# Layer 1's hidden rows and sliding-attention outputs kept in SBUF between matrix stages

## What was changed

The two round trips through DRAM are taken out. In swa, VectorE writes the normalised tile straight to the place in `region` where out1 reads it (`y_home`, k-tile 2g + chunk, columns 1 to 128), and `yt` and its store are gone. The two edge columns (0 and 129) still pass through `yt_edge`, since they have another partition layout, and four DMAs per group still move them, now to `region` in place of `scratch_y`. out1 starts with `resident=True`: no load, no wait. In up1 VectorE writes the product of gate and value to `hid[:, f, :]`, tile f of the first 22x128 columns of `region`; there are no `up_out` tiles, no wait for a store, and GpSimd issues nothing. down1 is `resident` too. Nothing else is edited, and the values are the same.

```diff
@@ gemm_stage @@
-        if load is not None:
+        if load is not None or resident:
             a_hi, a_lo = view(0, kt), view(0 if whole_f32 else kt * T, kt)
...
         if ffn:
-            TO = ffn[1].shape[1]
+            TO = OWN
             cv = [sb(f"{name}_conv{r}", [P, TO]) for r in range(4)]
-
-            out = [sb(f"{name}_out{r}", [P, TO]) for r in range(2)]
+            hid = net.region[:, 0:FT * TO].rearrange("p (k t) -> p k t", k=FT)
...
-                            if f >= 2:
-                                dve.wait_ge(stored[f % 2], base[f % 2] + 16 * (f // 2))
-                            dve.tensor_tensor(out[f % 2][:], cv[(b - 1) % 4][:], cv[b % 4][:], ALU.mult).then_inc(out_ready, 1)
+                            dve.tensor_tensor(hid[:, f, :], cv[(b - 1) % 4][:], cv[b % 4][:], ALU.mult).then_inc(out_ready, 1)
...
-                if ffn:
-                    for f in range(NB // 2):
-                        pool.wait_ge(out_ready, f + 1)
-                        pool.dma_start(ffn[1][f * P:(f + 1) * P, :], out[f % 2][:]).then_inc(stored[f % 2], 16)
@@ attention_stage @@
-        yt = two("yt", [P, CHUNKS, OWN if banded else QT])
+        yt = [] if banded else two("yt", [P, CHUNKS, QT])
+        y_home = net.region[:, 0:KD * EDGED].rearrange("p (k t) -> p k t", k=KD) if banded else None
...
-                        rows = y_d[g * 2 * P:(g + 1) * 2 * P, :]
-                        sp.dma_start(rows[:, 1:1 + OWN].rearrange("(c p) t -> p c t", c=2), yt[r][:]).then_inc(stored[r], 16)
                         for h in range(2):
                             for c in range(2):
                                 e = 4 * h + 2 * c
-                                sp.dma_start(rows[(2 * c + h) * HEAD:(2 * c + h + 1) * HEAD, 0:EDGED:OWN + 1], yte[r][:, e:e + 2],
-                                             allow_slow_non_contiguous=True)\
+                                sp.dma_start(y_home[halves[h], 2 * g + c, 0:EDGED:OWN + 1], yte[r][:, e:e + 2], allow_slow_non_contiguous=True)\
                                   .then_inc(stored[r], 16)
...
-                                            (slice(0, P), P, yt[w["r"]][:, w["chunk"], t:t + P]))
+                                            (slice(0, P), P, y_home[:, 2 * w["g"] + w["chunk"], 1:1 + OWN] if banded else yt[w["r"]][:, w["chunk"], t:t + P]))
@@ trunk @@
-            gemm_stage(nc, net, "out1", S_EDGED, net.w_o1, **own, load=net.y1_d, after=(net.w_up1, KD),
+            gemm_stage(nc, net, "out1", S_EDGED, net.w_o1, **own, resident=True, after=(net.w_up1, KD),
...
-            gemm_stage(nc, net, "up1", S_EDGED, net.w_up1, **own, norm=(1, 1, edged_ends, False), ffn=(1, net.hid1_d), after=(net.w_dn1, FT // 2))
-            gemm_stage(nc, net, "down1", S_OWN, net.w_dn1, kt=FT, kc=FT // 2, **own, load=net.hid1_d, hidden=True,
+            gemm_stage(nc, net, "up1", S_EDGED, net.w_up1, **own, norm=(1, 1, edged_ends, False), ffn=(1,), after=(net.w_dn1, FT // 2))
+            gemm_stage(nc, net, "down1", S_OWN, net.w_dn1, kt=FT, kc=FT // 2, **own, resident=True,
```

More of the change, by code:

```diff
@@ L209, in gemm_stage @@
                norm=None, next_x=None, load=None, plain=None, ffn=None, close=None,
-               exact=lambda b: False, exact_h=None, ring=None, after=None, started=True, hidden=False, derive=False):
+               exact=lambda b: False, exact_h=None, ring=None, after=None, started=True, hidden=False, derive=False, resident=False):
     NSEG = len(segs)
@@ L315, in gemm_stage @@
         stored, base = net.stored, [16 * n for n in net.stores]
-        for n in range(NB if plain else NB // 2 if ffn else 0):
-            net.stores[n % (4 if plain else 2)] += 1
+        for n in range(NB if plain else 0):
+            net.stores[n % 4] += 1
         part_in = [sem(f"part_in{r}") for r in range(PARTS if load is not None else 0)]
@@ L934, in attention_stage @@
         SPLITS = 6
-        N_ST = 5 if banded else 1
+        N_ST = 4 if banded else 1
         TURNS = 7
```

## The computation

```python
hl = modulate(rmsnorm(xl, g_mix_pre[1]), m_l[0], m_l[1])
yc, yl = mixer_swa(hc, hl, w_in_c, swa_sink, cos, sin, False)    # sliding attention, 16 heads of 64, 4 key/value groups
xl = xl + m_l[2] * rmsnorm(yl @ w_out[1], g_mix_post[1])
hl = modulate(rmsnorm(xl, g_ffn_pre[1]), m_l[3], m_l[4])
xl = xl + m_l[5] * rmsnorm(conv_ffn(hl, w_up[1], conv_w[1], conv_b[1], w_down[1]), g_ffn_post[1])

def conv_ffn(h, w_up, conv_w, conv_b, w_down):                   # D_FF = 2816
    u = h @ w_up                                                 # (tokens, 5632)
    u = convolution of width 3 over the tokens, per column, + conv_b
    gate, val = jnp.split(u, 2, axis=-1)
    return (jax.nn.silu(gate) * val) @ w_down
```

## The kernel as it stood

| | |
|---|---|
| Median of 3 timed runs | 1611.5 us (1611.25 to 1612.37) |
| Time of the profiled execution | 1606.0 us |
| Span of its slowest core (core 6) | 1603.9 us; the others 1599.0 to 1602.7 |
| TensorE busy, core 6 | 1375.3 us, 86% of the span |
| VectorE, ScalarE, GpSimd busy | 796.0, 627.6, 292.5 us |
| HBM read and written | 242.08 and 24.72 MB, 166 GB/s over the span |
| swa stage | 1338.4 to 1424.3 us of the span |
| out1, first to last product | 1428.3 to 1444.6 us |
| up1, first to last product | 1457.8 to 1539.2 us |
| down1, first to last product | 1553.1 to 1595.0 us |

### Its profile

How to read it: one execution, slowest core, us unless ns; L and a number is a source line. 1 busy time by engine, 2 the same in 40 slices (tenths; PEclk the granted TensorE clock), 3 DMA queues, 4 the chain that set the end, 5 groups by cost and what they waited for, 6 DMA issues and landing times. The chain is left out here.

```text
span 1603.9 us, 25259 instructions; the slowest of 8 cores (1599.0 to 1603.9 us)
## 1 busy us (share of the span) xinstructions
PE 1375.3 (86%) x9964; PEld 1234.0 (77%) x9964; DVE 796.0 (50%) x1520; ACT 627.6 (39%) x1157; POOL 292.5 (18%) x342
## 2 busy tenths in 40 slices
PE   3899999978997488669789999999998984977968
PEld 1799888866663265469789999999998883767967
DVE  1576632225542856646764454565337553734421
ACT  1574421235552542254553333344444432523310
POOL 0221100121100203112320111112324042401100
PEclk9899999989996699879899999999999997988989
DMA  9897633569825547383342222234545455336984
GB/s 270 260 294 223 187 103 97 160 199 284 259 90 156 200 160 235 119 261 134 120 133 83 90 76 89 80 128 141 167 139 132 156 183 163 112 102 193 312 267 139
DMA packets 118038, 268.45 MB, mean 167 GB/s; under 512 B 11904, under 2 KB 64544, under 8 KB 117792
## 3 DMA queue, kind: packets, MB, share of 16 engines
q1 hardware_dynamic: 89584, 214.67, 43.5%
q10 hardware_dynamic: 21840, 33.03, 6.3%
q0 software_dynamic: 6496, 19.14, 3.3%
HBM read 242.08 MB, written 24.72 MB: 166 GB/s over the span
## 5 line engine op out<-in xcount | busy, mean ns | idle before, releaser
L2899 PE MATMUL body_ps<-body_region,body_w_hi 128*128 128x388 f32 (+1 forms) x2496 | 534.2, 316 | 35.8 <-DVE body_w_lo L3016 18.3
L2899 PEld LDWEIGHTS body_ps<-body_region,body_w_hi 128*128 128x128 f32 x2496 | 413.5, 193 | 40.1 <-DVE body_w_lo L3016 23.3
L2899 PE MATMUL body_ps<-body_region,body_w_lo 128*128 128x388 f32 (+1 forms) x1248 | 357.1, 315 | 0.0
L1579 PE MATMUL proj_ps<-proj_area,proj_w_hi 128*128 128x512 f32 (+2 forms) x1040 | 254.1, 344 | 3.8 <-POOL proj_area L1744 3.4
L2899 PEld LDWEIGHTS body_ps<-body_region,body_w_lo 128*128 128x128 f32 x1248 | 224.6, 193 | 0.0
L3016 DVE TENSOR_TENSOR body_w_lo<-body_w_raw,body_w_hi 128x1024 fp32r<-128x1024 f32 (+1 forms) x132 | 160.2, 1215 | 82.1 <-ACT body_w_hi L2921 82.1
L1579 PEld LDWEIGHTS proj_ps<-proj_area,proj_w_hi 128*128 128x128 f32 x1040 | 182.7, 191 | 23.3 <-issue 3.7
L1579 PE MATMUL proj_ps<-proj_area,proj_w_lo 128*128 128x512 f32 (+2 forms) x520 | 167.6, 342 | 0.0
L2921 ACT ACTIVATE body_w_hi<-body_w_raw 128x1024 fp32r<-128x1024 f32 (+1 forms) x132 | 135.6, 1029 | 75.5 <-PE body_ps L2899 48.8
L3126 DVE SCALAR_TENSOR_TENSOR body_wide<-body_ps,pcol,body_wide 128x255 f32<-128x255 f32 (+1 forms) x176 | 89.3, 547 | 138.9 <-ACT body_wide L2996 137.7
L2996 ACT ACTIVATE body_wide<-body_ps,pcol 128x388 f32<-128x388 f32 (+1 forms) x88 | 51.3, 615 | 154.0 <-PE body_ps L2899 154.0
(11 more groups left out here) (338 smaller groups left out, 1916.6 us busy)
## 6 DMA issues: line engine op xcount, KB each, us to landing
body_w_raw<-in_w_up SPq DMA_DIRECT2D x60, 512.0 KB, 3.6
ring<-in_w_up SPq DMA_DIRECT2D x44, 512.0 KB, 5.7
gla_w_mod<-in_w_mod ACTq DMA_DIRECT2D x14, 1536.0 KB, 7.1
proj_w_raw<-in_w_a SPq DMA_DIRECT2D x41, 512.0 KB, 5.7
body_w_raw<-in_w_dn SPq DMA_DIRECT2D x32, 512.0 KB, 3.9
ring<-in_w_dn SPq DMA_DIRECT2D x16, 704.0 KB, 6.4
na_w_mod<-in_w_mod ACTq DMA_DIRECT2D x7, 1536.0 KB, 10.1
na_bias<-in_na_bias SPq DMA_DIRECT2D x8, 1280.0 KB, 14.5
```

Source lines behind the costliest of these rows:

```text
L1579: m = pe.matmul(ps[t % 3][:, at:at + n], wt[t % CUT_W][:, K * P:(K + 1) * P], h, start=(K == 0 and i == 0), stop=(K == KD - 1 and i == 2))
L2899: m = pe.matmul(at(j, s), wt[n % CUTS][:, w], h[s][:, K, :], start=(opens(t, K) and i == 0), stop=(shuts(t, K) and i == 2))
```

## On the chip

Faster: a run takes 0.98% less time than it did.

| | before | changed |
|---|---|---|
| Timed executions | 1611.25, 1611.5, 1612.37, 1655.0 us | 1593.69, 1597.37, 1666.6, 1684.8 us |
| Ratio of the undisturbed ones | | 0.9902, 95% interval 0.988 to 0.9923 |
| Profiled execution, its time | 1606.0 us | 1597.37 us, one of the four above |
| Span of its slowest core | 1603.9 us (core 6) | 1595.5 us (core 4) |

0.9902 of 1611.5 is 1595.7 us, 15.8 us less; predicted were 1593.7, within 1590.5 to 1598.5. In some executions of every kernel here the four cores of one die show a lower granted clock for long stretches and need some per cent longer; the ratios leave these out (1666.6, 1684.8 and 1655.0 above).

The account below looks back on a forecast made before the run. Bound: TensorE's DMA-ended pauses before out1 and down1, then the low clock. Gains of 4.1 (out1's start), 11.9 (pause before down1) and 1.8 (down1's clock) sum to 17.8 us: 1611.5 becomes 1593.7 us, range 1590.5 to 1598.5.

Parts of the forecast that it names:

- The pause before down1: Between up1 and down1: TensorE starts 11.9 us sooner, 0.4 a wait, 7.5 DRAIN and issue, 4.0 loads.
- the first rival: Turn to down1 stays, held by last weight tile or code fetch: gain 8.1 us, time 1603.4 us, chance 0.08.
- The start of out1: From swa's end to out1's first product: without the store of `yt` and the loads, TensorE starts 4.1 us sooner.
- The bound of +1.7 us on the slow side: At swa's end: the edge DMAs' landing, taken as unchanged, might be up to 1.7 us slower into SBUF.
- The clock: Down1's start: 1.8 us gained, bounds 1.1 and 2.7; out1 and up1 no change, 0.7 either way for each.
- four of nine pauses: Pauses of 1.9 to 2.4 us in dense work on all eight cores: four of nine lost the clock.
- The second and third rivals: Down1's weights late: ring dry, slower below 121 GB/s (0.03); a little dry or slow edge DMAs, losing 5-8 us (0.05).
- The threshold of 121 GB/s: In down1: the kernel is slower than before only if the second eight weight tiles arrive below 121 GB/s; measured 290.

Follow-up runs that it names:

- The repeat: The changed kernel, unedited, timed again beside the kernel with all additions: ratio 0.9881, median 1593.2 us.
- the kernel with two edge queues: The changed kernel with two of the last group's four edge DMAs issued on ScalarE's queue, two on SyncE's: ratio 0.9864.
- the two kernels with a filled pause before down1: The changed kernel with six, or two, unread TensorE products behind up1's last block: ratio 0.9888 with six; two executed once, no ratio.

## Review

### Why the prediction held, point by point

**The pause before down1** (11.9 us) was right in size and, to 0.2 us, in its parts. It is 1.98 us where 2.04 were worked out; VectorE ended 1.67 us after TensorE's last product and not 1.55, and TensorE started 0.17 sooner against the MEMSET than assumed. That GpSimd's DRAIN and not the loads is the larger part is shown by keeping the stores alone (pause 9.04) and by stopping them early (1.98). With 19 of the 22 stores kept, and every engine's code and branches in place, the turn took 0.36 us, so the first rival, another thing that ends at the same time, is out: the weight tiles were in flight in all of these kernels, in the changed one until 6.3 us after down1's first product (core 4).

The rule of the Trainium skill that stood beside this rival, a stall at a taken branch to code outside the fetched window (Runtime: NRT & Kernel Launch, "Instruction fetch mechanics"), would have shown as a longer turn: 0.36 us to the MEMSET leaves no room for one that differs from the turn to up1, even with the DMA at 381 GB/s right behind it. No run here shows such a stall; whether these branches leave the fetched window no row tells.

**The start of out1** (4.1 us) came out at 4.7 by the medians; the issue of `yt` and the loads went as worked out. The estimate was made on core 6, which waited 8.62 us before where the median core waited 8.92, which is 0.3 of it. Of the other 0.3, 0.17 is TensorE's start, which does not wait for the MEMSET and comes 0.04 us before it where 0.13 after it was assumed, and 0.13 the landing of the last edge DMA, 1.80 us where core 6 had 1.93 before. Over all, the edges into SBUF took 1.8 us each, those to DRAM 1.8 to 3.8 with a median of 2.1. The bound of +1.7 us on the slow side was not touched.

The Trainium skill's remark that HBM is the slowest target of a DMA's last write (DMA: Bandwidth & Descriptors, "Anatomy of one DMA") agrees with these rows in its direction, by 0.3 us of the median. But the store of `yt` that stood ahead on the same queue is gone too, and the shortest landings of all eight cores differ by 0.04 us only (1.82 to DRAM, 1.78 to SBUF), so how much of it is the target these rows don't separate.

**The clock was the term that was mis-sized.** The prediction took 1.8 us from down1, half of the cores losing 1.6, and nothing from out1 and up1, "with 0.7 either way for each". Measured in the first profile: 0.8 in down1, and 0.7 and 0.3 lost in out1 and up1. The net of the three is -0.2 us of gain in place of 1.8. With the 0.6 that out1's start gave above its estimate, 17.8 + 0.6 - 2.0 = 16.4, against 16.1 in the table (medians of stages don't quite add). The repeat, with four cores down in down1 as assumed, has 17.7.

In down1, 0.3 of the error is how the low clock's price was read: 2.7 us, from first product to ACTIVATE, holds the 0.27 us that a first block has at the full clock too. Down1 took 41.95 us before and 39.54 at the full clock, so there were 2.4 us to win. The other 0.7 is that in this profile seven of eight cores fell, each for 1.63 us. One half was not unlucky by itself: 15 of 24 cores fell (the changed kernel, its repeat and the kernel with two edge queues). The prediction's own count, four of nine pauses, depends on which pauses are called dense; of all of TensorE's pauses of 1.9 to 2.4 us in the trace before that began at the full clock, later than 300 us, 18 of 31 lost it.

In out1 and up1 the loss is not shown to be the change's. Out1's median was 16.24 us before, 16.94, 16.49 and 16.46 in those three kernels, but also 16.71 with ScalarE as issuer, where the start of out1 is that of the kernel before. The 0.7 is as large as the spread that the prediction had named.

What the prediction did not see is that the starts are linked on a core. Of the same 24 cores, the nine whose clock held in down1 had spent 16.0 to 16.4 us in out1's products, and the fifteen whose clock fell 16.6 to 17.5. So a core that loses more at the start of out1 is the one that loses 1.6 us again some 110 us later, and the slowest core collects both: in the two profiles of the changed kernel a core that kept its clock took 165.2 to 165.7 us from the edge unit to the end, one that lost it 167.6 to 169.2. The pause is needed for it: in the two kernels with a filled pause before down1, twelve of sixteen cores had spent over 16.6 us in out1, and none lost its clock. Why the two starts are linked was not tested; the link alone is shown.

**The second and third rivals**, a ring that runs dry or nearly so: blocks of down1 stand 4.92 us apart as before, no row of TensorE waits for `ring`, and with the clock held down1 took the same 39.54 us on all eight cores at once. The slowest tile took 8.4 us to land; it is wanted after 17.2. The threshold of 121 GB/s was far away.

**The chances**: faster by over 0.2% was given 0.94, and the upper end of the interval, 0.9923, is still 0.8% below one.

### What to carry to other kernels

A DMA that GpSimd issues as its last act before a barrier can be paid in full through GpSimd's DRAIN, even if nobody reads what it moves (7 us here; a store from ScalarE was not waited for). Look at the length of the DRAINs at the stages' ends, engine by engine, before the name on the consumer's wait is believed, and either keep the data on chip or issue the last such DMA early. When a pause has been cut to about two microseconds, what remains of its price is the clock behind it: price it per core, together with the starts ahead of it, and try a few products that nobody reads. Here two were enough before down1, in one execution. When a stage's gain is a few tenths of a per cent, measure from a landmark just ahead of the change, since the cores' arrival there varies by more than that.

### What had not been expected of the hardware

- GpSimd's DRAIN has the length of its last store's flight and 0.8 to 0.95 us more, wherever it stands: 6.3 to 7.8 us with the last store 10 us ahead of the stage's end, 5.9 to 8.2 us with it at the end, 0.04 us with none. ScalarE's, 0.12 to 0.16 us, ended with its last store still in flight.
- A stand of 1.98 us lost the clock on 15 of 24 cores, one of 1.54 us on none of eight. The low stretch was 3.4 us each time, for 1.63 us more in down1 (41.17 against 39.54, to the hundredth on every core).
- At the start of up1, a clock already at 1.00 gave 1.1 us and not the 2.8 that had been expected; the norm's work on ScalarE and VectorE lies ahead of its first blocks, but what paces them was not taken apart.
- Moving an issue from an idle engine to a busy one is not free even where the queue is: with ScalarE as the stores' issuer, up1's last hidden tile came 4.4 us later behind TensorE's last product than with GpSimd (6.1 against 1.7).
